# Hybrid SSD/conformer block, fp32 on TensorE: the state-space scan's TensorE steps are taken two at a time beneath the input projections

## The edit

`scan_step` acts behind k blocks 0 and 4 in place of 0, 2, 4 and 6, and takes two steps at a time. In the first layer a half still has four steps, behind k blocks 0, 0, 4, 4. In the second layer a half still has two, both behind k block 0 (behind block 4 the test `k // 2 < steps_per_half` fails). The steps, their order and the programs of all other engines are the same.

```diff
         def scan_step(k):
 
-            if k % 2 == 0 and k // 2 < steps_per_half:
+            if k % 4 == 0 and k // 2 < steps_per_half:
+                next(scan, None)
                 next(scan, None)
```

## The computation

```python
def ssd_scan(x, dt, A, B, C, h0):
    ...
    cb = jnp.einsum('bclgn,bcsgn->bgcls', Cc, Bc)
    y_diag = jnp.einsum('bgcls,bgrcls,bcsgrp->bclgrp', cb, lmat, xd)
    decay_s = jnp.exp(a_cum[..., -1:] - a_cum)
    states = jnp.einsum('bcsgn,bgrcs,bcsgrp->bcgrpn', Bc, decay_s, xd)
    ...
    y_off = jnp.einsum('bclgn,bcgrpn,bgrcl->bclgrp', Cc, prev, jnp.exp(a_cum))
    y = (y_diag + y_off).reshape(b, l, h, p)
    return y, final.reshape(b, h, p, n)

def mixer(u, h0_f, h0_b, conv_conf, conv_sc, lp):
    ...
    xs, Bm, Cm, dt, A = ssd_inputs(u[..., :SSD_IN], ...)
    y, s_f, s_b = ssd_bidir(xs, Bm, Cm, dt, A, h0_f, h0_b)
    ...
    y_conf = jax.nn.silu(layernorm(conv_conf(v * jax.nn.sigmoid(gt), ...), ...))
    y_sc = bg * conv_sc(cg * hh, lp['sc_w'], lp['sc_b'])
    return jnp.concatenate([y_ssd, y_conf, y_sc], axis=-1), s_f, s_b
```

## Baseline

| | before |
|---|---|
| median of 3 runs, us | 2171.69 (2168.53 to 2178.06) |
| the profiled execution's own time, us | 2168.34 |
| its span, us | 2166.6 |
| TensorE matmul busy, us (share of the span) | 2055.4 (95%) |
| VectorE busy | 1373.8 (63%) |
| ScalarE busy | 859.5 (40%) |
| GpSimd busy | 369.1 (17%) |
| scan beneath the projections, first layer (545 to 700 us): TensorE / VectorE busy of 155 us | 135.4 / 121.65 |
| scan beneath the projections, second layer (1760 to 1870 us): TensorE / VectorE busy of 110 us | 93.67 / 91.71 |
| mean granted TensorE clock, share of full speed | 0.982 |

### One profiled run, no edit

One profiled execution on the slowest core, in us unless ns is written; L12 is line 12 of the kernel. 1 busy time (PEld: TensorE's weight loads), 2 busy tenths in 40 slices (PEclk: granted clock), 3 DMA queues, 4 the chain that ended last, 5 costly groups with the idle time before them and its releaser, 6 DMA issues. The chain is left out here.

```text
span 2166.6 us, 28865 instructions
## 1 busy us (share of the span) xinstructions
PE 2055.4 (95%) x11565; PEld 1731.3 (80%) x11565; DVE 1373.8 (63%) x2103; ACT 859.5 (40%) x1464; POOL 369.1 (17%) x319
## 2 busy tenths in 40 slices
PE   6999999999889989999999999999999978889998
PEld 4888787987556778888878888888888756889998
DVE  4888874568777553688778762223737779555444
ACT  3323322446455344422222342222235636544443
POOL 0111100134112300211110021111003533301210
PEclk9999999999999989999999999999999999999999
DMA  7555553313223213255555523332531334344653
GB/s 285 195 179 187 193 199 112 120 45 110 70 89 116 78 58 117 78 194 186 188 185 188 186 63 107 96 97 97 187 114 42 110 106 138 98 136 137 189 171 127
DMA packets 251091, 291.06 MB, mean 134 GB/s; under 512 B 9342, under 2 KB 211022, under 8 KB 250958
## 3 DMA queue, kind: packets, MB, share of 16 engines
q1 hardware_dynamic: 249927, 286.95, 39.9%
q10 hardware_dynamic: 1031, 2.28, 0.3%
HBM read 288.02 MB, written 1.18 MB: 133 GB/s over the span
## 5 line engine op out<-in xcount | busy, mean ns | idle before, releaser
L185 PE MATMUL bank<-uh,split 128*128 128x512 f32 (+1 forms) x2016 | 730.1, 362 | 21.5 <-ACT xbc_pad L1623 6.5
L186 PE MATMUL bank<-ul,split 128*128 128x512 f32 (+1 forms) x2016 | 712.3, 353 | 0.0
L187 PE MATMUL bank<-uh,split 128*128 128x512 f32 (+1 forms) x2016 | 712.2, 353 | 0.0
L115 DVE TENSOR_TENSOR split<-raw,split 128x1024 fp32r<-128x1024 f32 (+1 forms) x296 | 355.7, 1202 | 483.6 <-ACT split L106 476.3
L106 ACT ACTIVATE split<-raw 128x1024 fp32r<-128x1024 f32 (+1 forms) x280 | 289.8, 1035 | 765.5 <-PE bank L187 753.3
L185 PEld LDWEIGHTS bank<-uh,split 128*128 128x128 f32 x2016 | 382.8, 190 | 94.6 <-issue 25.3
L186 PEld LDWEIGHTS bank<-ul,split 128*128 128x128 f32 x2016 | 383.2, 190 | 52.1 <-issue 3.1
L187 PEld LDWEIGHTS bank<-uh,split 128*128 128x128 f32 x2016 | 382.8, 190 | 52.4
L249 DVE SCALAR_TENSOR_TENSOR mod_acc<-raw_mod,cond,mod_acc 128x512 f32<-128x512 f32 x448 | 329.2, 794 | 0.0
L1103 POOL TENSOR_TENSOR hl<-hf,hh 128x512 fp32r<-128x512 f32 (+1 forms) x88 | 131.2, 1491 | 789.0 <-ACT hh L1114 789.0
L185 PE MATMUL bank<-hh,split 128*128 128x512 f32 (+1 forms) x740 | 254.1, 343 | 3.6 <-DVE split L115 3.5
(11 more groups left out here) (248 smaller groups left out, 2353.1 us busy)
## 6 DMA issues: line engine op xcount, KB each, us to landing
raw_mod<-in_w_mod SPq DMA_DIRECT2D x128, 512.0 KB, 5.4
raw<-in_ffn_w_gate SPq DMA_DIRECT2D x44, 1024.0 KB, 5.2
raw<-in_ffn_w_up SPq DMA_DIRECT2D x44, 1024.0 KB, 5.2
raw<-in_w_in SPq DMA_DIRECT2D x40, 1024.0 KB, 5.1
raw<-in_ffn_w_down SPq DMA_DIRECT2D x32, 1024.0 KB, 4.8
raw<-in_w_out SPq DMA_DIRECT2D x16, 1024.0 KB, 4.7
raw<-in_ffn_w_down SPq DMA_DIRECT2D x16, 768.0 KB, 4.3
decay<-cum_rows SPq DMA_DIRECT2D x48, 256.0 KB, 3.6
```

Of the source, the lines that this page charges most:

```text
L115: ins = K.nc.vector.tensor_tensor(wl[:, half, 0:kn, :], K.raw[:, slot, 0:kn, half * P:half * P + P], r32(wh[:, half, 0:kn, :]), ALU.subtract)
L185: K.nc.tensor.matmul(bank[:, 0:tn], wh[:, half, k, :], h, start=first and k == 0, stop=False)
L186: K.nc.tensor.matmul(bank[:, 0:tn], wh[:, half, k, :], l, start=False, stop=False)
L187: ins = K.nc.tensor.matmul(bank[:, 0:tn], wl[:, half, k, :], h, start=False, stop=last and k == kn - 1)
```

## Forecast, written ahead of the run

The prediction took a nearly full TensorE, with gaps waiting for VectorE, to bound the kernel. Switching -4, lost cover +8 and +3, and relief -4 us summed to +3 us: 2175 us, range 2164 to 2186 us.

## Timing with the edit

The edit hardly moved the run time (+0.48%).

| | median, us (lowest to highest) | runs |
|---|---|---|
| before | 2169.97 (2168.13 to 2178.06) | 11 |
| after | 2180.88 (2177.76 to 2187.41) | 11 |

The ratio after to before is 1.0048, with a 95% interval of 1.0035 to 1.0061: 10.4 us slower, and at least 7.6 us.

A forecast was written before the change was run, and what follows sets the result against it.

The forecast's parts named there:

- That waits bound the change, +3 us in the sum: Scan in both layers: longer TensorE waits for VectorE's answers outweigh saved switching and shorter waits elsewhere, +3 us in all.
- lost cover: First layer: the second step of a pair loses 1.6 us of cover while needing VectorE's answer; five pairs, +8 us.
- relief: First steps of pairs gain as much cover, so the 2.5 us state wait and some decay waits shrink, -4 us.
- That decay waits only follow VectorE's pace and move: TensorE's waits for decay products, beyond those that shrink: they follow VectorE's pace and only move, with no cost counted.
- Second layer +3 us: Second layer's scan: four pairs lose cover, with blocks of half the columns, about 0.8 us each, +3 us.
- Visits -4 us: Both layers: about 0.2 us of switching per visit saved, 26 and 14 visits, at most 8 us, half counted, -4 us.

## Looking back

### Why the prediction was right in its range and short in its size

**Main cause.** The kernel became 10.4 us slower mainly because two steps of the scan in a row leave TensorE idle in longer gaps, and TensorE runs at half clock behind such gaps, where the matmuls of the input projection (the product matmuls) start 0.43 us apart in place of 0.23 us. In the traces, length times (1 - granted clock) goes from 1.7 to 10.2 us in the first layer's scan. In the mean of all executions, those of the kernel before from another occasion, it goes from 40.2 to 48.8 us. With the gaps of the changed kernel filled by fillers, matmuls of constants whose result nothing uses, it went back to 40.6 us, and half of the loss was gone (ratio 1.0024 in place of 1.0048) although the rest of the time rose by 2.7 us with the fillers.

The account of the stage, 10.2 us longer in the two traces:

- idle time +6.4 us (27.66 against 21.25 us);
- matmuls at half clock about +8 us: 9.5 against 1.7 us by the granted clock, without the 0.7 us that fall on idle time. This is still an upper bound, since it takes every matmul and every pause between matmuls to last twice as long there;
- fewer visits, that is, turns of TensorE from the projection to the scan and back: what is left, about -4 us (a little less where that bound is too high). The trace counts 51 visits to the scan in this stage before and 27 after.

The means of the executions agree with it: the clock loss rose by 8.6 us and the rest by 2.3 us; the account gives +8.5 us and +6.4 - 0.7 - 4 = +1.7 us.

**That waits bound the change, +3 us in the sum: right in kind.** The prediction put 8 us of lost cover in the first layer against 4 us of relief, a net of 4 us. The idle time shows 6.4 us. The relief was put on the wrong wait: the wait for the second sequence's state (2.5 us) was to shrink and grew to 3.9 us, because that state is the second step of its pair. The transposes of the first sequence waited 3.3 us in place of 1.9 us, just the k blocks that were taken from between them. With pairs in the transposes and states alone the kernel took 5.7 us more (ratio 1.0026).

**That decay waits only follow VectorE's pace and move: wrong engine and wrong sign.** A decay wait is TensorE's wait for the decay product of a unit, one of the short matmul groups that make up most of the scan. These waits grew from 9.0 to 13.0 us. VectorE itself waits for ScalarE, which delivers a decay every 1.83 us; single steps 2.18 us apart stay behind that, a second step without k blocks between them waits 1.2 us. With pairs only in the halves that hold mostly units the kernel took 7.4 us more (ratio 1.0034), where the prediction had next to nothing to lose. Most of that is the clock: span x (1 - clock) rose by 7.9 us.

**Second layer +3 us: not seen.** With pairs there alone the ratio was 1.0001 (0.9987 to 1.0015, so up to 3.3 us). The stage took 138.35 us before and 138.40 us after, with 1.4 us more idle time and length times (1 - granted clock) 1.7 us less.

**Visits -4 us: right in size.** The prediction took 0.2 us for each of 40 visits in both layers and counted half. The first layer alone gave about 4 us for 24 visits, near 0.2 us each. A merged pair of units without a wait takes 1.22 us beyond the product's pace (614.17 to 615.85 us, less two starts of 0.23 us), one unit alone 0.79 us (607.25 to 608.50 us, less the same), so the pair saves 0.36 us.

**The failed step is the term that is missing: the clock.** The prediction counted waits as time lost once. In the profile before, one stretch at half clock already stood behind a wait of 2.07 us (product matmuls 0.43 us apart at 588 to 590 us against 0.23 us), so a change that lengthens waits had to be charged for what follows them, about 8 us. Without the clock the terms come to +6.4 + 0 - 4 = +2.4 us, next to the +3 us of the forecast, but by luck: the first layer's waits were put 2.4 us too low and the second layer's 3 us too high. With the clock the sum is +10 us, as measured. The time fell in the upper half of the range and on the side of slower. "Within 0.5%", which had the chance of 0.69, came true by a hair: the ratio is 1.0048 and its interval reaches 1.0061.

"TensorE: Matmul & The Clock Gate" of the Trainium skill (Part 1, What's actually happening) names two states of the clock gate, at 1.2 and 2.4 GHz, and says that the throttled one is the default and is released by activity. Its section "Why this matters for your kernels" advises against idle gaps between bursts of matmuls. The traces agree: the product's pace is 0.23 us at a granted clock of 1.00 and 0.43 us at one of 0.50, the two levels of 2.4 and 1.2 GHz, and the slow one stands behind idle gaps. In the trace of the changed kernel the gaps were 1.90 us and longer, or 1.50 and 1.17 us in a row.

**What stays open.** The clock loss of whole executions is not settled place by place. With pairs in the state and transpose halves alone it rose by 7.9 us, while the trace of that kernel shows only 5.2 us in the stage (1.7 us before); the rest lies in stretches that the change does not touch and that vary between executions (12.0 us in the 992.6 us between the two mixers' scans before, 15.4 us after, 18.8 us in that kernel, one execution each). How the 10.4 us split exactly between waits and clock can't be told from the totals: at equal mean clock (0.980) the executions after are still 6.7 us longer (2176.6 against 2169.9 us), two executions against eight. And the cost of the filled kernels was measured but not explained: the fillers can overrun their waits, and the same edit moved a wait. With the unfilled kernel's long waits filled, the clock fell behind a later wait instead, which ended only when ScalarE's decay was there; how much of the half clock in the changed kernel is absorbed in this way is not known.

### What to carry to other kernels

A wait on a busy TensorE costs its length and then what the clock loses behind it, so keep dependent short steps apart by independent matmuls, even when each visit has a price: here 24 visits saved in the first layer gave about 4 us and lost about 14 us. Before two steps are merged, look for the slowest producer between them, one engine further back if the waited-for engine waits itself (here ScalarE behind VectorE, 1.83 us per unit). Fillers in the gaps of the changed kernel brought the clock back (clock loss 48.8 to 40.6 us), but the rest of the time rose by 2.7 us, and in the kernel before they brought nothing (ratio 1.0018). Time won ahead of a wait that another engine sets only makes that wait longer, and the clock can fall there instead (the wait grew from 1.08 to 2.58 us, and 6.8 us at half clock followed).

### What the runs showed of the hardware that was not expected

A fall of the clock is partly a matter of the execution. The state product behind one and the same 2.52 us wait took 1.98 us in the profiled execution of the kernel before and 3.52 us in that of a kernel whose first layer is the same. Half clock also came behind two gaps of 1.50 and 1.17 us with one unit between them, and in the same trace not behind two of 1.47 and 1.26 us with one unit between them. It did not come behind a gap of 1.89 us in the kernel before, nor behind one of 1.99 us in the changed kernel, and came behind one of 1.88 us, ahead of the same transposes as the one of 1.89 us, in the kernel with pairs in the unit halves alone. So a gap is not to be judged by its length alone. Executions of one and the same kernel differed in mean clock from 0.978 to 0.984 (the kernel before, two and seven executions), and their mean spans with it from 2175.2 to 2165.5 us: a good part of its scatter of 13 us goes with the clock.
